# Four first chunks of w_in taken side by side while x arrives

### What does this kernel compute?

```python
def mixer(h, conv_hist, pool_hist, pos0, w_in, ...):
    proj = jnp.einsum('btd,de->bte', h, w_in)        # h = rmsnorm(x, g), 2048 -> 3 * 1024
    a, gate, xb = proj[..., :C_CONV], proj[..., C_CONV:2 * C_CONV], proj[..., 2 * C_CONV:]
    u = a * jax.nn.sigmoid(gate)
    u_full = jnp.concatenate([conv_hist, u], axis=1)
    c = depthwise_causal_conv(u_full, w_dw, b_dw)    # 31 taps
    c = jax.nn.silu(head_layernorm(c, ln_g, ln_b))   # 8 heads of 128
    p = multiscale_pool(pool_hist, xb, pos0, w_pool, pool_scale)
    return jnp.einsum('bte,ed->btd', jnp.concatenate([c, p], axis=-1), w_out), ...

x = x + mixer(rmsnorm(x, norm_mix_g), ...)
x = x + sq_relu_mlp(rmsnorm(x, norm_ffn_g), w_up, w_down)   # 2048 -> 8192 -> 2048
y = rmsnorm(x, final_norm_g)
```

### What does the change do?

It replaces the beginning, up to MAIN, and reorders MAIN's first half. The first four chunks are g 0, g 1, a 0, a 1. They are loaded in four quarters of 512 features (one transfer holds that quarter of all four chunks), issued first on GpSimd's queue with no wait. TensorE takes each 128 features of x, as they come, against all four chunks; in block 1 the fourth chunk joins late, since its bank is free later. The small blocks of all four share one bank. Chunk x 7 comes next, and in the middle of it the sum of squares of block 1. The squares are made for two chunks of x at once. VectorE multiplies the values a 0 and a 1 by rs into a buffer ahead of the sigmoids, and the product with the sigmoid then needs no step on GpSimd; from gate 2 on the old form stays. The ring refills only once R of group 0 has landed. Banks are given by a table in place of a rotation.

```diff
-FIRST = [("g", 0), ("a", 0), ("g", 1), ("a", 1), ("g", 2)]
-MAIN = [("x", 7), ("x", 6), ("cv", 0), ("g", 3), ("ln", 0), ("a", 3), ("cv", 1), ("x", 5), ("ln", 1), ("g", 4),
-        ("cv", 2), ("a", 4), ("ln", 2), ("pm", 3), ("x", 4), ("cv", 3), ...
+FIRST = [("g", 0), ("g", 1), ("a", 0), ("a", 1)]
+MAIN = [("x", 6), ("g", 2), ("cv", 0), ("a", 2), ("ln", 0), ("g", 3), ("cv", 1), ("a", 3), ("ln", 1), ("x", 5), ("cv", 2),
+        ("g", 4), ("ln", 2), ("pm", 3), ("a", 4), ("x", 4), ("cv", 3), ...
-CHUNKS = FIRST + [("a", 2)] + [it for it in MAIN if it[0] in "gax"]
-MIXED = [("a", 2, 0), ("g", 0, 2), ("a", 2, 1), ("a", 0, 2), ("g", 1, 2), ("a", 1, 2), ("g", 2, 2), ("a", 2, 2)]
+CHUNKS = FIRST + [("x", 7)] + [it for it in MAIN if it[0] in "gax"]
+GATE_FIRST = [(0, 0), (0, 2), (0, 1), (1, 0), (1, 2), (1, 1)]
+JOIN, SUM0, SUM2 = 5, 1, 7
...
 def sync_program():
             for i in range(8):
                 eng.dma_start(out=XS0[:, 2 * i:2 * i + 2, :], ...).then_inc(s_x0[i], 16)
-            eng.wait_ge(s_w[3], 16)
-            eng.dma_start(out=XS2, ...).then_inc(s_x2, 16)
+                if i == 3:
+                    eng.dma_start(out=XS2, ...).then_inc(s_x2, 16)
...
 def gpsimd_program():
-            load_w(0)
+            for q in range(4):
+                eng.dma_start(out=WQ[:, :, q, :], in_=wq_d[q].rearrange("p (n e) -> p n e", n=4)).then_inc(s_wq[q], 16)
...
-            eng.wait_ge(s_x0[4], 16)
-            load_w(1)
-            eng.wait_ge(s_x0[7], 16)
-            for b in range(2, 5):
-                load_w(b)
-            for j, tb in GATE_ORDER[:2]:
-                sig_times_rs(j, tb)
-            eng.wait_ge(s_x1[4], 16)
+            eng.wait_ge(s_x1[2], 16)
+            load_w(4)
+            eng.wait_ge(s_x1[6], 16)
             load_w(5)
...
-            for j, tb in GATE_ORDER[2:9]:
-                sig_times_rs(j, tb)
-            for n in range(6):
-                load_w(NR + n)
+            eng.wait_ge(s_r, 64)
...
 def tensor_program():
-            ...
             for c in range(16):
-                ...
+                if c % 4 == 0:
+                    eng.wait_ge(s_wq[c // 4], 16)
+                scaled(0, c)
+                for n, (kind, j) in enumerate(FIRST):
+                    b = begin((kind, j, 0))
+                    ins = eng.matmul(bank(b), W16[n][:, c, :], HT[:, c, 0:512], start=(c == 0), stop=(c == 15))
+                    ...
+            for c in range(16):
+                scaled(1, c)
+                for n, (kind, j) in enumerate(FIRST):
+                    if n == 3 and c < JOIN:
+                        continue
+                    ...
+                if c == SUM0:
+                    sum_pairs(0)
+                if c == SUM2:
+                    ...            # sum of squares and the small blocks of all four chunks
+            slot = weights(4)
+            b = begin(("x", 7, 0))
+            for c in range(16):
+                ins = eng.matmul(bank(b), W16[slot][:, c, :], HT[:, c, 0:512], start=(c == 0), stop=(c == 15))
+                if c == 7:
+                    sum_pairs(1)
+            ...
 def scalar_program():
-            prepare(0, XS0, s_x0, 0)
-            rsqrt_row(0, 0)
-            tables(SIGM)
-            ...
+            for p in range(8):
+                prepare(0, p)
+                ...
+            for p in range(8):
+                prepare(1, p)
+                if p == 1:
+                    rsqrt_row(0, 0)
+                if p == 5:
+                    rsqrt_row(0, 2)
+            rsqrt_row(0, 1)
             tables(SIGM)
-            for tb in (1, 2):
-                for j in range(3):
-                    sigmoid(j, tb)
+            for j, tb in GATE_FIRST:
+                sigmoid(j, tb)
...
 def vector_program():
+            def scale_a(j, tb):
+                ...
+                eng.tensor_tensor(out=AF2[j][:, c0:c0 + n], in0=src, in1=RSB[:, c0:c0 + n], op=ALU.mult).then_inc(s_read["dve"], 1)
+            def first_glu(j):
+                for i, tb in enumerate((0, 2, 1)):
+                    ...
+                    eng.tensor_tensor(out=dst, in0=AF2[j][:, c0:c0 + n], in1=SIG[j][:, c0:c0 + n], op=ALU.mult).then_inc(s_gl, 1)
+                ...
...
+            for step in (gate, scale_a):
+                for j in range(2):
+                    step(j, 1)
+            first_glu(0)
+            pool_in(7, 0)
+            first_glu(1)
+            pool_in(7, 1)
+            pool_in(7, 2)
             eng.wait_ge(s_par, 48)
             taps(0)
             taps(1)
+            pooling(7)
```

More of the change, by code:

```diff
@@ L63, in build @@
     xr_d = dr("xr", [4, 128, 4 * NTOK])
-    win_d = dr("w_in", [24, 128, D])
+    wq_d = dr("w_first", [4, 128, D])
+    win_d = dr("w_in", [20, 128, D])
     wout_d = dr("w_out", [16, 128, D])
@@ L142, in build @@
         XS2 = view(o_z, F32, 16 * 94).rearrange("p (c t) -> p c t", c=16)
-        SQA = [view(o_z + 6016 + s * 2048, F32, 512) for s in range(4)]
+        SQP = [view(o_z + 6016 + s * 4096, F32, 1024) for s in range(2)]
         SQ2 = view(o_z + 6016 + 8192, F32, 16 * 94)
-        ACCA = view(o_z + 6016 + 8192 + 6016, F32, NCOL)
+        ACCP = [view(o_z + 20224 + s * 4096, F32, 1024) for s in range(2)]
+        ACC2 = view(o_z + 28416, F32, 94)
+        AF2 = [view(o_hc + s * NCOL * 4, F32, NCOL) for s in range(2)]
         XB = [view(o_p + s * XW * 4, F32, XW) for s in range(2)]
@@ L166, in bank, with unit @@
             return psum[:, b, 0:n]
-        units, RANK = {}, {}
+        units, RANK, BANK, PREV = {}, {}, {}, {}
         reader_of, count = [], {"act": 0, "dve": 0}
-        def unit(name, engine):
-            units[name] = len(reader_of)
-            count[engine] += 1
+        last_in = [None] * 8
+        OPEN_UNITS, LATER = 15, (4, 5, 6, 0, 7, 3, 1, 2)
+        def unit(name, engine, b=None, reads=1):
+            n = len(reader_of)
+            if b is None:
+                b = LATER[(n - OPEN_UNITS) % 8]
+            units[name] = n
+            count[engine] += reads
             reader_of.append((engine, count[engine]))
             RANK[name] = count[engine]
[L179 to L189, removed]
+            BANK[name], PREV[name] = b, last_in[b]
+            last_in[b] = reader_of[-1]
+        for n, (kind, j) in enumerate(FIRST):
+            unit((kind, j, 0), "dve", n)
+        unit(("ss", 0, 0), "act", 7)
+        unit(("ss", 0, 2), "act", 2)
+        unit("four", "dve", 1, reads=4)
+        for n, (kind, j) in enumerate(FIRST):
+            units[(kind, j, 2)] = units["four"]
+            RANK[(kind, j, 2)] = RANK["four"] - 3 + n
+            BANK[(kind, j, 2)] = BANK["four"]
+        for (kind, j), b in zip(FIRST, (4, 5, 6, 0)):
+            unit((kind, j, 1), "dve", b)
+        unit(("ss", 0, 1), "act", 7)
+        for tb, b in enumerate((3, 1, 2)):
+            unit(("x", 7, tb), "dve", b)
+        assert len(reader_of) == OPEN_UNITS
         for kind, j in MAIN:
@@ L230, in done @@
             return units[name] + 1
-        LAST = [done((kind, j, 2)) for kind, j in CHUNKS]
+        LAST = [max(done((kind, j, tb)) for tb in range(3)) for kind, j in CHUNKS]
         LAST += [done(("wo", d, 2)) for d in range(16)]
@@ L239, in build @@
         BLK_WO, BLK_UP = 24, 40
+        HTD, SQN, ACN = {}, {}, {}
+        for tb in range(2):
+            for p in range(8):
+                late = 9 if tb else p >= 5
+                HTD[(tb, p)] = SQN[(tb, p)] = p + 1 + late
+                ACN[(tb, p)] = p + (11 if tb else 4 * (p >= 4))
+        SQN[2], ACN[2] = 6, 7
         GI = {jt: n + 1 for n, jt in enumerate(GATE_ORDER)}
@@ L244, in build @@
                 RSI[(k, tb)] = 3 * k + tb + 1
+        RSI[(0, 2)], RSI[(0, 1)] = 2, 3
         RSI[(2, 1)], RSI[(2, 2)], RSI[(2, 0)], RSI[(2, 3)] = 7, 8, 9, 10
@@ L251, in build @@
         s_wl = [sem("w_late_in%d" % i) for i in range(NLATE)]
+        s_wq = [sem("w_first_in%d" % i) for i in range(4)]
         s_x0 = [sem("x0_in%d" % i) for i in range(8)]
@@ L287, in load_xhist @@
                 if k == 0:
-                    eng.wait_ge(s_acc, 34)
+                    eng.wait_ge(s_acc, ACN[(1, 7)])
                     eng.wait_ge(s_hta, 16)
@@ L375, in gpsimd_program @@
                 eng.memset(U[s][:, PC + NSEQ * 34:UW], 0.0).then_inc(s_const, 1)
-            eng.wait_ge(s_x0[4], 16)
-            load_w(1)
-            eng.wait_ge(s_x0[7], 16)
-            for b in range(2, 5):
-                load_w(b)
-            for j, tb in GATE_ORDER[:2]:
-                sig_times_rs(j, tb)
-            eng.wait_ge(s_x1[4], 16)
+            eng.wait_ge(s_x1[2], 16)
+            load_w(4)
+            eng.wait_ge(s_x1[6], 16)
             load_w(5)
+            for j in range(3):
+                load_hist(j)
             eng.wait_ge(s_x1[7], 16)
             load_w(6)
-            for j in range(3):
-                load_hist(j)
```

(196 more changed lines are left out.)

11 lines of the change are left out of this document (6 added, 5 removed), and 2 rows, old and new, of the table MAIN.

### What does the profiler show before the change?

The page is one execution under the profiler, slowest core; times in us unless marked ns, Lnnn a source line. Parts: engine busy times, 40 slices in busy tenths (PEclk is TensorE's granted clock), DMA queues, the critical chain, the costliest instruction groups (busy, mean ns, idle before and its releaser), DMA issues.

```text
span 1358.5 us, 23403 instructions; the slowest of 8 cores (1353.8 to 1358.5 us)
## 1 busy us (share of the span) xinstructions
PE 1312.1 (97%) x9210; PEld 654.7 (48%) x9210; DVE 448.8 (33%) x805; ACT 320.7 (24%) x598; POOL 118.6 (9%) x211
## 2 busy tenths in 40 slices
PE   3979999999999999999999999999999999999996
PEld 1444455444444444444444444444444444444565
DVE  3664756644332121221212212222122221223375
ACT  4615665643341110000111000012100001111123
POOL 1221121000000000000000000000000000001000
PEclk9999999999999999999999999999999999999998
DMA  8979675587467444444444444443444434447033
GB/s 188 230 149 194 118 151 101 120 228 171 68 106 129 78 65 76 72 69 78 65 76 74 67 78 66 75 74 67 78 66 75 76 65 78 68 73 125 1 140 124
DMA packets 42218, 135.94 MB, mean 100 GB/s; under 512 B 4688, under 2 KB 10960, under 8 KB 41680
## 3 DMA queue, kind: packets, MB, share of 16 engines
q0 software_dynamic: 25488, 89.73, 40.2%
q1 hardware_dynamic: 16624, 44.73, 11.6%
HBM read 201.37 MB, written 12.11 MB: 157 GB/s over the span
## 4 chain that ended last, share of the span: by engine, by line
PE 91%; DMA 2%; DVE 2%; issue 2%; ACT 1%; SPq 0%; POOL 0%; DVEq 0%; ACTq 0%; POOLq 0%
PE psum L567 35%; PE psum L577 26%; PE psum L519 9%; PE psum L431 8%; PE psum L590 8%; PE psum L488 3%; PE psum L465 1%; DMA arena<-arena 1%; DMA arena<-xs 1%; PE psum L512 0%; POOL arena L367 0%; DVE arena L939 0%; SPq L302 0%; PE psum L438 0%; DVE arena L1061 0%
## 5 line engine op out<-in xcount | busy, mean ns | idle before, releaser
L567 PE MATMUL psum<-arena 128*128 128x512 bf16 (+1 forms) x3072 | 472.9, 317 | 0.0
L577 PE MATMUL psum<-arena 128*128 128x512 bf16 (+1 forms) x2304 | 354.4, 317 | 0.0
L567 PEld LDWEIGHTS psum<-arena 128*128 128x128 bf16 x3072 | 230.6, 98 | 242.3 <-issue 1.1
L791 ACT ACTIVATE arena<-arena 128x512 bf16<-128x512 f32 (+1 forms) x192 | 90.0, 499 | 733.1 <-DVE arena L1044 733.1
L577 PEld LDWEIGHTS psum<-arena 128*128 128x128 bf16 x2304 | 172.9, 98 | 181.3
L1044 DVE SCALAR_TENSOR_TENSOR arena<-psum,arena 128x512 f32<-128x512 f32 (+1 forms) x192 | 96.9, 532 | 374.5 <-PE psum L567 369.4
L1018 DVE TENSOR_TENSOR arena<-psum,arena 128x512 f32<-128x512 f32 (+1 forms) x192 | 98.0, 533 | 340.5 <-PE psum L577 281.1
L431 PE MATMUL psum<-arena 128*128 128x512 bf16 (+1 forms) x1056 | 167.0, 318 | 2.8 <-DVE arena L896 2.1
L431 PEld LDWEIGHTS psum<-arena 128*128 128x128 bf16 x1056 | 83.2, 98 | 85.3 <-issue 7.5
L590 PE MATMUL psum<-arena 128*128 128x64 bf16 (+3 forms) x1024 | 119.1, 279 | 1.5 <-ACT arena L791 1.5
L519 PE MATMUL psum<-arena 128*128 128x512 bf16 (+1 forms) x768 | 118.3, 317 | 0.4 <-DVE arena L914 0.4
(11 more groups left out here) (70 smaller groups left out, 481.3 us busy)
## 6 DMA issues: line engine op xcount, KB each, us to landing
arena<-w_up POOLq DMA_DIRECT2D x64, 512.0 KB, 5.2
arena<-w_down POOLq DMA_DIRECT2D x64, 512.0 KB, 5.2
arena<-arena SPq DMA_DIRECT2D x32, 400.0 KB, 7.9
arena<-w_in POOLq DMA_DIRECT2D x24, 512.0 KB, 9.9
arena<-xs SPq DMA_DIRECT2D x16, 512.0 KB, 12.2
arena<-w_out POOLq DMA_DIRECT2D x16, 512.0 KB, 7.8
arena<-xr SPq DMA_DIRECT2D x3, 2176.0 KB, 25.2
y<-arena SPq DMA_DIRECT2D x8, 576.0 KB, 3.0
```

The source lines that it names most:

```text
L567: ins = eng.matmul(bank(b, n), W16[slot][:, c, :], H2T[:, c, c0:c0 + n], start=(c == 0), stop=(c == 15))
L577: ins = eng.matmul(bank(b, n), W16[slot][:, f, :], AT[:, f, c0:c0 + n], start=(f == 0), stop=(f == 15))
L791: eng.activation(out=AT[:, f, c0:c0 + n], in_=RR[k % 3][:, 0:n], func=AF.Square).then_inc(s_at, 1)
```

### How long did it take before?

| | before |
|---|---|
| median of 3 runs (lowest to highest) | 1360.02 us (1358.18 to 1360.2) |
| profiled execution, its own time | 1359.52 us |
| span of its slowest core (all cores 1353.8 to 1358.5) | 1358.5 us |
| TensorE matmuls busy in the span | 1312.1 us (97%) |
| VectorE, ScalarE, GpSimd busy | 448.8, 320.7, 118.6 us |
| granted TensorE clock, mean of the cores | 0.992 to 0.994 |

### What did the forecast say?

Up to the first convolution, loads and one chain of small steps bound the kernel, not TensorE. Starting it 21 us earlier, less 7.7 owed, plus 2.7 from the clock, some given back, made 1346 us, between 1337 and 1358.

### Faster or slower?

Change in run time: +1.2%.

The changed kernel takes 1377.89 us (median of 4 runs) against 1359.66 us for the kernel before on the same chips. The ratio is 1.0124, with a 95% interval of 1.011 to 1.0139: slower by 1.24%, some 17 us. (One run at 1611.96 us was disturbed, and the ratio leaves it out.) The profiled execution took 1375.98 us; its slowest core, core 1, has a span of 1374.9 us, against core 3 and 1358.5 us before: 16.4 us more. All eight cores show the same three waits: 27.9 to 31.8 us for the first weights, 3.6 at the first head's statistics, 4.8 to 7.0 at the eighth convolution.

The account below looks back on a forecast made before the run.

Parts of the forecast that it names:

- The total of the transfers: Loads before the first convolution: same bytes come in, x 13 us a half, last piece of x near 48 to 50 us.
- The 14 us for the four chunks: First weights: the forecast's own estimate of the time the first four chunks take to load, about 14 us.
- finish the four chunks near 54 us: First blocks on TensorE: with the last piece of x landing near 48 to 50 us, the four chunks end near 54.
- a wait of 12.1 us: Before the first convolution: 12.1 us of TensorE idle, taken as before the second chunk of weights; the change was to remove it.
- a small debt: VectorE before gate 2: two poolings come first, so the first head's statistics may wait; some gain given back, no separate size.
- near 79: First convolution: starts near 79 us instead of 100, after the copy lands near 78 and TensorE is filled until 77.
- 21 less 7.7, plus 2.7: First convolution 21 us earlier, one chunk of 7.7 us owed later, another 2.7 us from the clock's dip going.
- The rival of the forecast: Slower end: x lands 10 us later, copy no earlier, gate 2 behind poolings holds TensorE; about 1366 us; slower had chance 0.12.

### Why was the prediction wrong?

The forecast was 1346 us, faster by 14; the change made the kernel slower, by 1.24%.

**The total of the transfers was right, their order was not.** The forecast added up bytes: x and the four chunks in by 48 to 50 us. The last piece of x did land at 49.4. (The 14 us for the four chunks agree with the kernel before, where 1.07 MB of weights came in from 27 to 34 us; 2.1 MB take 13.6 us at that rate.) But the forecast took the weights to come in beside x at an even pace, and let TensorE finish the four chunks near 54 us; it finished at 71.7. The two queues were served packet for packet (1999 of x, 1913 of weights from 5 to 40 us), and since the new layout writes the weights in rows of 1 KB and x comes in rows of 4 KB, x took 7.52 MB and the weights 1.91. The second half of x, which TensorE can use only after the first, overtook the weights that the first half needs; the fourth quarter landed at 44.9 us, and TensorE waited 28.1 us for the quarters. The same bytes in rows of 4 KB brought that quarter in at 26.9 us and the kernel to 1367.7 us; holding the second half of x back until the weights were in gave 33.5 and 1367.6. This is the step that failed: it cost the gain, about 10 us. The Trainium skill, page "DMA: Bandwidth & Descriptors", section "Queues, rings and completion order", says that an engine takes turns between the queues it has work for, a whole packet at a time, and that such a packet is typically some 9 to 17 descriptors. The two counts above agree with the turns; how many of the rows counted here make up one turn they do not show.

**TensorE needs longer behind x than was allowed.** The forecast let TensorE finish 4 to 6 us after the last piece of x. With the weights in rows of 4 KB that piece landed at 49.7 us and the four chunks were done at 60.9, 11 us later: the first block was done only at 40.3, and the second, with the small blocks and the sums between, took another 20.6. So some 7 of the 17.7 us are not a matter of the order.

**A wait was misread.** The forecast took a wait of 12.1 us in the kernel before for one on the second chunk, which taking the chunks side by side would remove. It is TensorE's first wait, for the first chunk, which lands at 11.8; the second lands at 25.7 and is used from 28.8 on. Nothing was to be gained there: in the changed kernel the first wait lasts 18.1 us, until the first quarter lands at 17.9.

**The main cause of being slower than before is the ring, and the forecast did not see it.** The change refills the ring only after the first copy, and from there on one chunk for each one that is taken, so GpSimd's queue runs five chunks behind where it ran. What it owes it pays in bursts, when a wait for a sigmoid is over. The largest comes at 245 us: seven chunks within 4 us, beside the copy that the eighth convolution waits for. The copy took 21.2 us in place of 12.5, TensorE waited 6.3 us, the convolution took 6.48 us in place of 3.91. A smaller one, three chunks, cost a wait of 1.6 us at the third convolution. With nothing but five chunks refilled at once both waits went and the kernel went from 1377.9 to 1367.3 us: 10 of the 17 us, though the beginning was as late as before.

**The order on VectorE was named, but as a small debt.** The forecast said that two poolings ahead of the third gate might delay the first head's statistics. They did: 3.56 us of wait and 1.6 us more for the next chunk, at a granted clock of 0.83. With gate and pooling chunk swapped that wait went and the kernel took 1373.1 us, 4.8 less, a difference not far above the noise; part of the gain came back as a wait for the second copy.

**What held.** The first copy has no weights beside it and takes 11.0 us from its first issue (80.9 to 91.9), against 19.6 before; no wait is left at the first convolution, and it takes 3.98 us in place of 6.65. The forecast had it start near 79. It started at 96.1, and at 85.4 with the weights in larger pieces.

**The sum.** The forecast added up 16.0 us (21 less 7.7, plus 2.7) and gave 2 of them back. Against the 16.0, the first convolution came 17.1 us late, the ring cost 10.5 at the eighth and third convolutions, and the order on VectorE 5.2: 32.8 us. From 1359.7 us before, 16.0 less and 32.8 more make 1376.5; 1377.9 were measured. The rival of the forecast, 1366 us by x landing late, the copy no earlier than before and the gate behind the poolings, had the right sign and one right part; x was not late, and the copy landed 8 us earlier. With the weights in rows of 4 KB, the ring refilled and the gate moved, the kernel took 1357.2 us, 3.1 less than the kernel before. So the idea of the change is worth something once its side effects are undone. The rest to the forecast lies in two places: the first convolution starts at 85.3 and not near 79, since the four chunks are done at 60.7 and not at 54, and 7.3 us are lost at the second convolution (5.1 of wait and 2.2 of slower work), whose copy in that kernel stands beside the refill.

### What carries over to other kernels?

When two queues load at once, work out what lands first, not only when all has landed. Here that was a matter of counting packets, not bytes. Let what is needed later wait for what is needed now, or give the urgent one packets as large as the other's. Before a wait is counted as a gain, look when it ends and which transfer ends it: a wait that starts at time 0 is for the first load, and bringing later loads forward does not shorten it. A queue of loads that is put behind by some chunks pays for them in a burst at its next free moment; look which transfer on the critical path is issued then. When work is taken out of the beginning, write down for every engine what now stands ahead of the first result that the next stage needs.

### What did the runs show of the hardware?

Rows of 1 KB did not slow a queue by themselves. Alone, the queue of the weights moved 0.84 MB in the 5.5 us up to the fourth quarter's landing at 33.5 (28 to 34 us, second half of x held back), some 150 GB/s, and in the kernel before 1.07 MB in rows of 4 KB from 27 to 34 us, 154 GB/s. What they cost here is the share beside another queue with larger rows.

The granted clock fell while TensorE waited for the first weights. From 40 to 50 us, with 18 matmuls, it was 0.67 of full speed on average, between its two levels, 1.2 and 2.4 GHz. The 16 matmuls that followed the last quarter took 6.56 us, 410 ns each; in the kernel before, 75 matmuls of the same width took 16.35 us in the second block, 218 ns each. So the low clock cost some 3 us there (16 times 192 ns) on top of the wait.
